# Two stacked blocks on one core: GpSimd multiplies the residual by the new root for all channel tiles but the first

### Which function is being tuned?

```python
x = x + rms_norm(y, norm_mix_post[l])     # end of the first mixer
h = rms_norm(x, norm_ffn_pre[l])
f = conv_gated_mlp(h, w_up[l], conv_ffn_w[l], conv_ffn_bias[l], w_down[l])
x = x + rms_norm(f, norm_ffn_post[l])     # end of the first block
# second block
xn = rmsnorm(x, norm_mix_pre[l]); proj = xn @ w_in[l]
...
x = x + rmsnorm(mix_out, norm_mix_post[l])
hn = rmsnorm(x, norm_ffn_pre[l])
u = jnp.square(jax.nn.relu(hn @ w_up[l]))
x = x + rmsnorm(u @ w_down[l], norm_ffn_post[l])
```

### What was edited?

The multiplications by `root` at the three boundaries, in VectorE's loop before (two single tiles, then seven pairs), go to GpSimd for tiles 1 to 15: tile 1 alone, then seven pairs. VectorE keeps the multiplication of tile 0, with a semaphore of its own, and all additions. The order of VectorE's other instructions stays. GpSimd waits for the same two conditions as VectorE (the settled `x` of the boundary before, and `root`), after its sum of squares; it does nothing of this at the last norm.

```diff
+            def weigh_rest(post):                        # GpSimd
+                at_least(pool, x_settled, 8 * POST[post])
+                pool.wait_ge(root_ready, post + 1)
+                for k, tiles in [(1, 1)] + [(k, 2) for k in range(2, 16, 2)]:
+                    nc.gpsimd.tensor_tensor(x[:, k:k + tiles, :], x[:, k:k + tiles, :], bcast(root[:, :], tiles),
+                                            ALU.mult).then_inc(x_weighed, tiles)
...
                 if norm in POST:
                     sum_squares(norm)
+                    if norm != N_POSTF2:
+                        weigh_rest(norm)
...
-            def weigh(k, tiles):                         # VectorE
-                tt(x[:, k:k + tiles, :], x[:, k:k + tiles, :], bcast(root[:, :], tiles), ALU.mult
-                   ).then_inc(x_weighed, tiles)
+            def weigh_first():
+                tt(x[:, 0:1, :], x[:, 0:1, :], bcast(root[:, :], 1), ALU.mult).then_inc(first_weighed, 1)
...
             def add_y(post, y, gain, k, tiles):
-                dve.wait_ge(x_weighed, 16 * POST[post] + k + tiles)
+                if k:
+                    dve.wait_ge(x_weighed, 15 * POST[post] + k + tiles - 1)
+                else:
+                    dve.wait_ge(first_weighed, POST[post] + 1)
...
                 dve.wait_ge(root_ready, post + 1)        # post_and_pre
+                weigh_first()
                 for k in range(2):
-                    weigh(k, 1)
                     add_y(post, y, post_gain, k, 1)
                 for q in range(8):
...
-                    if q < 7:
-                        weigh(2 * q + 2, 2)
```

More of the change, by code:

```diff
@@ L282, in build @@
         x_weighed = sem("x_weighed")
+        first_weighed = sem("first_weighed")
         x_settled = sem("x_settled")
```

### What did one profiled run look like?

One profiled execution on the slowest core, in us unless ns is written; L12 is line 12 of the kernel. 1 busy time (PEld: TensorE's weight loads), 2 busy tenths in 40 slices (PEclk: granted clock), 3 DMA queues, 4 the chain that ended last, 5 costly groups with the idle time before them and its releaser, 6 DMA issues.

```text
span 2435.5 us, 48725 instructions
## 1 busy us (share of the span) xinstructions
PE 2414.1 (99%) x20658; PEld 2388.6 (98%) x20658; DVE 1635.5 (67%) x2097; ACT 1190.6 (49%) x1453; POOL 59.3 (2%) x57
## 2 busy tenths in 40 slices
PE   9999999999999999999999999999999999999999
PEld 9999999999999999999999999999999999999998
DVE  8998587765776577687777655554866555555554
ACT  6445655534554455665654444445543443444444
POOL 0300100000000000100000000001000000000001
PEclk9999999999999999999999999999999999999999
DMA  9565556555565555565555566655465655655552
GB/s 295 174 190 174 191 177 202 192 190 190 190 199 194 195 190 189 166 199 172 184 165 185 167 193 196 194 190 191 160 207 196 197 192 190 194 195 196 194 191 104
DMA packets 308076, 459.51 MB, mean 189 GB/s; under 512 B 14789, under 2 KB 156370, under 8 KB 307922
## 3 DMA queue, kind: packets, MB, share of 16 engines
q1 hardware_dynamic: 304112, 456.34, 57.8%
q10 hardware_dynamic: 3810, 0.94, 0.2%
HBM read 455.15 MB, written 2.11 MB: 188 GB/s over the span
## 4 chain that ended last, share of the span: by engine, by line
PE 82%; DVE 3%; ACT 1%; issue 1%; DMA 0%; DVEq 0%; ACTq 0%
PE ps L692 25%; PE ps L694 25%; PE ps L693 25%; PE ps L788 1%; DVE w_split L1752 1%; PE ps L786 1%; PE ps L789 1%; ACT w_split L1128 1%; PE ps L785 0%; DVE square_sum L1752 0%; PE ps L732 0%; PE ps L728 0%; PE ps L729 0%; DVE val_conv L1755 0%; DVE y L1752 0%
## 5 line engine op out<-in xcount | busy, mean ns | idle before, releaser
L1752 DVE TENSOR_TENSOR w_split<-raw,w_split 128x1024 fp32r<-128x1024 f32 (+1 forms) x856 | 1046.6, 1225 | 760.6 <-ACT w_split L1128 758.6
L1128 ACT ACTIVATE w_split<-raw 128x1024 fp32r<-128x1024 f32 x853 | 900.0, 1059 | 1064.5 <-PE ps L694 1014.5
L692 PE MATMUL ps<-h_split,w_split 128*128 128x256 f32 x3904 | 1083.6, 278 | 2.7 <-DVE w_split L1752 2.7
L694 PE MATMUL ps<-h_split,w_split 128*128 128x256 f32 x3904 | 1079.0, 276 | 0.0
L693 PE MATMUL ps<-h_split,w_split 128*128 128x256 f32 x3904 | 1079.0, 276 | 0.0
L692 PEld LDWEIGHTS ps<-h_split,w_split 128*128 128x128 f32 x3904 | 733.6, 188 | 4.2 <-DVE w_split L1752 3.4
L693 PEld LDWEIGHTS ps<-h_split,w_split 128*128 128x128 f32 x3904 | 732.9, 188 | 0.6
L694 PEld LDWEIGHTS ps<-h_split,w_split 128*128 128x128 f32 x3904 | 732.9, 188 | 0.0
L692 PE MATMUL ps<-act_split,w_split 128*128 128x256 f32 x2240 | 620.4, 277 | 1.0 <-DVE act_split L1755 0.6
L693 PE MATMUL ps<-act_split,w_split 128*128 128x256 f32 x2240 | 619.2, 276 | 0.0
L694 PE MATMUL ps<-act_split,w_split 128*128 128x256 f32 x2240 | 619.1, 276 | 0.0
(11 more groups left out here) (274 smaller groups left out, 1597.1 us busy)
## 6 DMA issues: line engine op xcount, KB each, us to landing
raw<-w_up SPq DMA_DIRECT2D x152, 1024.0 KB, 5.1
raw<-w_in SPq DMA_DIRECT2D x114, 1024.0 KB, 5.3
raw<-w_down SPq DMA_DIRECT2D x108, 1024.0 KB, 5.0
raw<-w_out SPq DMA_DIRECT2D x32, 1024.0 KB, 5.0
raw<-w_in SPq DMA_DIRECT2D x16, 512.0 KB, 5.1
raw<-w_branch_m SPq DMA_DIRECT2D x8, 1024.0 KB, 5.3
raw<-w_branch_a SPq DMA_DIRECT2D x8, 1024.0 KB, 5.2
outT<-x SPq DMA_DIRECT2D x7, 256.0 KB, 2.1
```

Of the source, the lines that this page charges most:

```text
L692: nc.tensor.matmul(out, hi[:, cols], rhs[:, k, 0:T], start=start, stop=False)
L694: return nc.tensor.matmul(out, lo[:, cols], rhs[:, k, 0:T], start=False, stop=stop)
L1128: nc.scalar.activation(split_home(n)[0], raw[:, slot, half:half + 1024], ACT.Copy).then_inc(hi_ready, 1)
L1752: return nc.vector.tensor_tensor(out, a, b, op)
```

### What were the times without the change?

| | |
|---|---|
| time, median of 3 runs | 2436.34 us (2435.49 to 2437.22) |
| profiled execution: its own time, its span | 2437.26 us, 2435.5 us |
| TensorE busy | 2414.1 us (99% of the span) |
| VectorE busy | 1635.5 us (67%) |
| ScalarE busy | 1190.6 us (49%) |
| GpSimd busy | 59.3 us (2%) |
| share of TensorE in the chain that ended last | 82% |

### Faster or slower?

Run time went up by 0.57%.

The changed kernel takes 2450.22 us (2449.48 to 2450.52) against 2435.91 us before in the same comparison: ratio 1.0057, 95% interval 1.0045 to 1.0070. It is slower by 14.3 us. The profiled execution took 2450.52 us with a span of 2448.7 us, 13.2 us more than before.

The account below looks back on a forecast made before the run. TensorE was taken as the bound at the boundaries, except for a starting gap the change leaves alone; freed VectorE time buys nothing and GpSimd keeps ahead, so the sum is close to zero: 2436.8 us, range 2434.5 to 2440.5.

Parts of the forecast that it names:

- Behind the gap VectorE is already ahead of TensorE, so its freed time buys nothing.: After TensorE's starting wait at each boundary: about 15.5 us of multiplications taken off VectorE in all gain no time.
- 0.2 us of slack: Tiles 2 and 3 at a boundary: first high half ready near 299.5, wanted by TensorE near 299.7.
- the gap at the start: TensorE's 2.12 us wait for the first high half of `h_split` at a boundary; claimed untouched by the change.
- The rival that was named: GpSimd beside busy VectorE needs 3.66 us a pair, last pair 7 us late per boundary, about 2457 us; slower: chance 0.13.
- the 1.83 us taken as its price alone: GpSimd's forecast time for multiplying a pair at a boundary, 0.92 us a tile against TensorE's 1.41 us.
- a fall of TensorE's clock: Clock 0.94 over 28 us around the third boundary, about 1.7 us, which could come or go at each boundary.

### Why was the prediction wrong?

**What was forecast.** No change within 0.2%, 2436.8 us; measured were 2450.22 us against 2435.91 us, 0.57% slower.

**The main cause.** A VectorE instruction with two inputs in SBUF waits for about one GpSimd instruction when that one reads SBUF. With the multiplication by the root on GpSimd, an addition of 128x256 on VectorE took 1.50 us instead of 0.42 us, and a low half 1.50 us instead of 0.48 us, within the 11.2 us that GpSimd worked at the first boundary. TensorE therefore began the fifth tile 13.0 us after ScalarE's start on the root at each boundary, instead of 7.8, 9.3 and 9.4 us: 12.5 of the 13.2 us by which the profiled execution grew. The kernel before with GpSimd multiplying constants into a spare tile that nobody reads took 2455.79 us against 2436.65 us. The changed kernel with GpSimd filling the same tiles, in the same order and with the same signals but without a read, took 2434.55 us. So the presence of the reads costs, and the way through another engine does not by any amount seen here. The Trainium skill states this contention in "SBUF — State Buffer", section "Who interferes with whom"; both runs agree with it.

**The step that failed.** "Behind the gap VectorE is already ahead of TensorE, so its freed time buys nothing." The first half was read from VectorE's lengths of before, 0.42 to 0.68 us, and taken to hold beside a working GpSimd. At those boundaries GpSimd had been idle, so no row of that stretch could show it. The forecast had the addition of tiles 2 and 3 done 3.6 us after VectorE's first multiplication by the root (295.34 to about 298.9), with 0.2 us of slack for TensorE and later pairs gaining on it. Measured, that addition ended after 7.2 us (294.76 to 302.00), and the next pair followed 4.5 us later (additions at 300.23 and 304.76), while TensorE needs 2.82 us for two tiles. The second half held as far as the runs show: with GpSimd only filling the tiles, VectorE had the multiplications off its list without being held up, and the kernel gained 2.1 us, 0.1%; one fall of the clock less in its profile, about 1.6 us, can nearly explain that.

A second step failed, by less. The forecast said that nothing changes in the gap at the start, as VectorE keeps tile 0. But GpSimd begins on tile 1 at the same time, and VectorE's addition of tile 0 took 0.83 us instead of 0.42. TensorE's first matmul came 2.5 us after ScalarE's start on the root at each boundary instead of 2.1 us, about 1.2 us of the loss in all.

**The rival that was named** had the right neighbours and the wrong victim: GpSimd, slowed by VectorE, bringing the last pair late, at 2457 us. GpSimd took 1.50 us for a pair, less than the 1.83 us taken as its price alone, and VectorE's waits do not name it once. The engine that fell behind was the one that had been relieved.

**The trace before held a sign.** In the stage ahead of the first boundary GpSimd sums squares beside VectorE's splits. The timeline of VectorE and then of GpSimd in the kernel before:

```profile
275.11 1.23 DVE L1752 TENSOR_TENSOR w_split<-raw,w_split 128x1024 fp32r<-128x1024 f32 x1 [1.55 <-ACT w_split L1128]
277.77 1.61 DVE L1752 TENSOR_TENSOR w_split<-raw,w_split 128x1024 fp32r<-128x1024 f32 x1 [1.44 <-ACT w_split L1128]
```

```profile
275.63 1.85 POOL L1700 TENSOR_TENSOR square_sum<-square_sum,squares 128x512 f32<-128x512 f32 x1 [0.93 <-ACT squares L1141]
277.56 0.74 POOL L1704 TENSOR_TENSOR square_sum<-square_sum 128x256 f32<-128x256 f32 x1
```

The split that starts first (275.11) keeps its 1.23 us, and GpSimd's addition, begun beside it, ends 1.15 us after the split. The split that starts when GpSimd is already at work (277.77, after 277.56) takes 1.61 us. In this stage whoever comes second pays. So the 1.83 us that the forecast took as GpSimd's price for a pair most likely held a wait of some 0.7 us, and the mean of all splits, 1225 ns, hides the one that paid.

**Size and clock.** The forecast put 1.7 us on a fall of TensorE's clock and let it come or go by itself at each boundary. The size fits the kernel before: at the two boundaries with a mean clock of 0.94 over 28 us the fifth tile began 1.5 and 1.6 us later than at the one with 1.00. In the changed kernel the clock was 0.88, 0.94 and 0.88, which by that reckoning is about 5.0 us, but it adds nothing to the late tiles: the fifth tile came 13.0 us after the start on the root at all three, and TensorE waited for it each time. With one tile at a time the clock was 0.94, 0.94 and 1.00, in sum as before the change, and the kernel was still 9.0 us slower. Why the clock stays at its lower level (1.2 instead of 2.4 GHz) for longer in the changed kernel is not isolated. At the first boundary it fell at about 297.4 (matmuls of 0.28 us become 0.41 us), 0.7 us after the wait at the start, which was 2.5 instead of 2.1 us, and ahead of TensorE's first wait for a late half (ended at 298.95); so late tiles did not start this fall, though they may have drawn it out. That is one profile of each kernel.

### What carries over to other kernels?

Before elementwise work goes from VectorE to an idle GpSimd, count VectorE's two-input SBUF instructions in the same stretch: each of them may stand for about the length of a GpSimd instruction that reads SBUF, and relief of the busy engine becomes a brake on it. Look in the trace for a place where both already run together, and compare single instructions by start and length there, not means. Where the move must be made, short GpSimd instructions do less harm: one tile instead of two took the loss here from 14.3 to 9.0 us. And before a lower clock is booked as a cost, follow one tile from a fixed start: where TensorE waits for that tile anyway, the clock ahead of it cost nothing.

### What did the runs show of the hardware?

The two engines take turns. GpSimd's pairs of the changed kernel, one by one, with the addition of 128x512 on VectorE beside the second of them (start us, length us):

```profile
298.57 1.45 POOL L1713 TENSOR_TENSOR x<-x,root 128x512 f32<-128x512 f32 x1
299.99 1.46 POOL L1713 TENSOR_TENSOR x<-x,root 128x512 f32<-128x512 f32 x1
301.41 1.72 POOL L1713 TENSOR_TENSOR x<-x,root 128x512 f32<-128x512 f32 x1
```

They followed each other every 1.42 us while VectorE did instructions of 128x256 (starts at 297.15, 298.57 and 299.99, beside VectorE's at 297.39, 298.81 and 300.23), and 1.68 us passed to the next pair after the addition of 128x512 (301.41 to 303.09). The ends show the turns, though the two engines' records overlap: GpSimd's pair ends 1.13 us after the VectorE instruction before it (298.89 to 300.02, and 302.00 to 303.13), and VectorE's instruction ends 0.28 us after GpSimd's (300.02 to 300.30), the addition of 128x512 0.55 us after (301.45 to 302.00). The two sum to the 1.42 and the 1.68 us. So GpSimd also waits for VectorE, and both lose. ScalarE, which read the same tiles in the same stretch, kept its 0.51 us for a high half.
